# Hybrid trunk layer on one core: sums of squares in two rounded parts, masks made earlier, and the chunks' ends in another order

## The chip, the core and the metric

The kernel runs on one core of a Trainium2 chip. A core has TensorE (PE in the profile, with its weight loads as PEld), VectorE (DVE), ScalarE (ACT), GpSimd (POOL) and SyncE (SP), which here issues nearly all transfers; SBUF holds the working data and PSUM, in eight banks, what TensorE writes. The metric is device time in microseconds (us). The kernel before takes 2840.01 us (median of three runs, 2838.42 to 2840.51).

## The reference

One layer mixes 2048 tokens of width 1024 by three branches and merges them with sigmoid gates. What matters here are the two recurrent branches, in chunks, and their norms:

```python
h = rmsnorm(x, norm_w[l]); proj = einsum('bsd,dc->bsc', h, w_in[l])        # one wide projection
# B: HGRN2, 4 heads of 128: S_t = diag(f_t) S_{t-1} + k_t v_t^T, o_t = S_t^T q_t
y_b = head_rmsnorm(o_b, hgrn_norm_w[l]) * silu(b_z)
# C: gated DeltaNet, 8 value heads of 128, 4 key heads
qc, kc = l2norm(q), l2norm(k)                                              # sums of squares over 128
sol = triangular_solve(eye + m, rhs)                                       # per chunk
e = uc - wc @ state; o = qi @ state + aqk @ e; state = exp(gl) * state + ks^T e
y_c = head_rmsnorm(o_c, gdn_norm_w[l]) * silu(c_z)
merged = sum_i gates_i * (y_i @ w_out_i); x = rmsnorm(x + merged @ w_o, final_norm_w)
```

Both norms need a sum of squares over the 128 channels of a head, for every token.

## The kernel before

All activations lie with channels on partitions and tokens along the free axis. The program has four blocks, with a barrier of all engines between them: `norm_and_transpose`, `project` (projections, convolutions, gates), `recur` (both recurrences, in 16 chunks of 128 tokens) and `merge`. No scheduler moves anything: each engine runs its list in the order in which the code writes it, and semaphores order the engines among each other.

The end of `project`: the last pair of column tiles makes four results in the buffer `ring`, which SP stores (line 713). At its end SP waits until every store has landed (line 754), and only then comes the barrier. POOL makes one 128x128 mask there, `causal`, by `fill_masks`. SP also loads the first chunk's queries and keys (line 747).

The first chunk of `recur`: POOL makes the operands `la_t` of the decays (line 1449), then the masks `upper` and `lower` by `fill_masks` (lines 124 to 152, with `affine_select` at 136), and then multiplies the decays `dec` (line 1459). DVE turns these into `ak`, which goes to DRAM and comes back as the blocks `X` that DVE inverts by substitution; their inverses go through DRAM too, to `T` and `R`.

A chunk `w` of the loop, at its end, on PE: the outputs o of branch C in two groups of four heads (`products_o`, lines 1696 and 1697), the state's increment (`products_ds`, 1710), the norm of C's outputs (`norm_c`, 1723: a matrix of ones times the squares `sqc`), the outputs of branch B (`products_ho`, 1731 and 1732), the second `norm_c`, B's state increment (`products_hds`, 1738), the norms of the keys and queries two chunks on (`norms(v + 1)`, 1546) and the norm of B's outputs (`norm_h`, 1744). The next chunk begins with `turn_v` (1584). These norms are float32 products, each of which shows as two passes in the trace.

ACT makes the squares: `square_c` (1887, from the banks of the outputs) and `square_h` (1909). It also takes logarithm and exponential of the sums (`rstd_c`, 1913 and 1915; `key_norms`, 1819 and 1821; `rstd_h`, 1919 and 1921). POOL makes the squares of keys and queries (line 1444).

DVE at a chunk's end: `weigh_c` twice, `state_c` (2138), `weigh_h` (2121, which waits for `square_h`), `result_c(0)` (2127), `state_h` (2143, which reads the bank HB[1] with B's state increment) and `result_c(1)`. The norm of B on PE is written to the same bank HB[1], so that `norm_h` has two waits:

```python
def norm_h(w):
    wait(pe, w, "hs_done", 4)        # state_h of DVE has read HB[1]
    wait(pe, w, "sqh_ready", 1)      # the squares are there
    mm(HB[1][:], keep["ones"][:], sqh[:], start=True, stop=True).then_inc(sems["m_hn"], 1)
```

Of the kernel before, what the change touches and what calls it, by code (L numbers as in the profile page):

```python
# [16 lines left out]
F32 = mybir.dt.float32  # L17
# [217 lines left out]
def norm_and_transpose(nc, dm, io, keep, h_dram, front):  # L235
# [10 lines left out]
    with ExitStack() as c:  # L246
# [3 lines left out]
        ht = sb("ht", [P, HT, K, P])  # L250
        wsm = sb("wsm", [P, K, 2 * V])
        stat = sb("stat", [P, T, 3])
        small = sb("small", [2 * V, 2, BLK])
# [251 lines left out]
def project(nc, dm, io, keep, front, h_dram, s_dram, y_dram, g_dram):  # L505
# [78 lines left out]
    with ExitStack() as c:  # L584
        sb_ = lambda n, s, d=F32: c.enter_context(nc.sbuf_tensor(n, s, d))
        raw = [front["raw0"], sb_("w_raw", [P, 2, K, P])]
# [6 lines left out]
        ring = sb_("ring", [P, RING, BLK])  # L593
# [20 lines left out]
        out_done = [sem(f"out_done{r}") for r in range(RING)]  # L614
# [61 lines left out]
        with nc.Block() as block:  # L676
            @block.sync
            def _(sp):
# [37 lines left out]
                for p in range(N):  # L716
# [38 lines left out]

            @block.gpsimd
            def _(pool):
# [22 lines left out]
                fill_masks(pool, keep["masks"], masks_set, masks_cut)  # L780
# [50 lines left out]
            def _(act):  # L831
# [108 lines left out]
                for p in range(N):  # L940
# [327 lines left out]
def recur(nc, dm, io, keep, front, lead, s_dram, y_dram):  # L1268
# [18 lines left out]
    with ExitStack() as c:  # L1287
        sb = lambda n, s, d=F32: c.enter_context(nc.sbuf_tensor(n, s, d))
        more_masks = {"upper": sb("upper", [P, LEVELS, P]), "lower": sb("lower", [P, 1, P])}
        masks = {**keep["masks"], **more_masks}  # L1290
        masks_set, masks_cut = (c.enter_context(nc.semaphore("r_" + n)) for n in ("masks_set", "masks_cut"))
# [3 lines left out]
        la_t = sb("la_t", [P, 2, V, P], F32R)  # L1295
        ones_r, later_r = sb("ones_r", [P, P], F32R), sb("later_r", [P, P], F32R)
        db, dec, eg = sb("db", [P, V, P]), sb("dec", [P, V, P]), sb("eg", [P, V, P])
        sq, rn, qkn = front["squares"], sb("rn", [P, 2, Q * P]), sb("qkn", [P, 2, Q * P])
# [4 lines left out]
        qg, ks, r, e = sb("qg", [P, V, P]), sb("ks", [P, V, P]), sb("r", [P, V, P]), sb("e", [P, V, P])  # L1303
        S, sqc = sb("S", [P, V, P]), sb("sqc", [P, V, P])
        yc, yh = sb("yc", [P, 2, V, P]), sb("yh", [P, 2, H, P])
# [3 lines left out]
        vht, kht, sqh, SH = (sb(n, [P, H, P]) for n in ("vht", "kht", "sqh", "SH"))  # L1309
# [5 lines left out]
        def count(**each):  # L1315

            for n, k in each.items():
# [7 lines left out]
              h_exp=8, h_inv=1, e_h=1, e_ready=2, kht_ready=1, sqh_ready=1, sqc_ready=2, rnh_ready=2, rnc_ready=4, x_banked=1, x_ready=1, xt_ready=1)  # L1325
        count(sq_ready=1, la_ready=2, db_ready=1, dm_ready=1, dx_ready=8, qg_ready=1, ks_ready=1, qe_ready=1, ke_ready=1)
# [24 lines left out]
        with nc.Block() as block:  # L1351
            @block.sync
            def _(sp):
# [3 lines left out]
                def load_k(w):  # L1357
                    wait(sp, w - 1, "qkn_ready", 2)
                    wait(sp, w - 1, "sq_ready", 1)
                    sp.dma_start(kin[:], s_dram[of_c:of_c + NK, :, cut(w)].rearrange("t p n -> p t n")).then_inc(k_in, 16)  # L1360
# [39 lines left out]
                def lead_in():  # L1400

                    for u in range(2):
# [34 lines left out]
            def _(pool):  # L1437
# [38 lines left out]
                def decayed_queries(w):  # L1476
                    wait(pool, w, "eg_ready", 2)
                    wait(pool, w - 1, "m_o", 2)
                    tt(heads(qg), free_ap(qkn[:, 0, :], 0, [[P, Q], [0, 2], [1, P]]), heads(eg), ALU.mult).then_inc(sems["qg_ready"], 1)
# [7 lines left out]
                def state_operands(w):  # L1487
                    u = w % 2
                    wait(pool, w, "e_h", 1)
                    wait(pool, w - 1, "m_ho", 1)  # L1490
                    tt(qe[:].rearrange("p (h n) -> p h n", n=P), hin[:, u, QH:QH + H, :], egh[:], ALU.mult).then_inc(sems["qe_ready"], 1)
# [10 lines left out]
                tt(pairs[:], keep["ident"][:], more_masks["upper"][:, 0, :], ALU.add).then_inc(pairs_set, 1)  # L1502
# [4 lines left out]
                for w in range(win):  # L1507
# [19 lines left out]
                    if v < win:  # L1527
                        differences(v, 0)

            @block.tensor  # L1530
            def _(pe):
# [8 lines left out]
                def norms(v):  # L1540
# [4 lines left out]
                    for g in range(2):  # L1545
                        mm(M[g][:], keep["ones"][:], sq[:, g, :], start=True, stop=True).then_inc(sems["m_ssq"], 1)
# [172 lines left out]
                def norm_c(w, g):  # L1719
# [3 lines left out]
                    mm(G[g][:], keep["ones"][:], four(sqc, g), start=True, stop=True).then_inc(sems["m_n"], 1)  # L1723
# [41 lines left out]
                for w in range(win):  # L1765
# [44 lines left out]
            def _(act):  # L1810
                nc.scalar.preload_act_table_set(TABLES)
                fn, eps = nc.scalar.activation, keep["eps"][:, 0:1]
                mean = 1.0 / P / P

# [70 lines left out]
                def square_c(w, g):  # L1885
                    wait(act, w, "m_o", g + 1)
                    fn(four(sqc, g), M[2 + g][:], ACT.Square).then_inc(sems["sqc_ready"], 1)
# [35 lines left out]
                fn(sq[:].rearrange("p a (b n) -> p (a b) n", n=P), kin[:], ACT.Square).then_inc(sems["sq_ready"], 1)  # L1923
# [6 lines left out]
                level_exp(0, 0)  # L1930
                blocks_in(0)
# [9 lines left out]
                for w in range(win):  # L1941
# [25 lines left out]
                    level_exp(w, 7)  # L1967
                    copy_e(w)
# [15 lines left out]
            def _(dve):  # L1984
# [122 lines left out]
                def weigh_c(w):  # L2107
                    u = w % 2
                    if w >= 2:
                        dve.wait_ge(yc_out[u], 16 * (w // 2))  # L2110
                    for g in range(2):
                        wait(dve, w, "sqc_ready", g + 1)
# [3 lines left out]
                def weigh_h(w):  # L2116
# [3 lines left out]
                    wait(dve, w, "sqh_ready", 1)  # L2120
# [46 lines left out]
                dve.wait_ge(masks_cut, 2 * LEVELS + 2)  # L2167
# [60 lines left out]
def merge(nc, dm, io, keep, front, lead, y_dram, g_dram, out):  # L2228
# [8 lines left out]
    with ExitStack() as c:  # L2237
# [6 lines left out]
        gt = sb("gt", [P, 3, BLK])  # L2244
        tmp = sb("tmp", [P, 2, BLK])
        xr = front["rows"]
        fw = sb("fw", [P, dm.d])
# [306 lines left out]
def hybrid_trunk(nc, io, out):  # L2554
# [5 lines left out]
    with ExitStack() as c:  # L2560
# [7 lines left out]
        raw0 = sb("w_raw0", [P, 2, dm.kt, P])  # L2568
        with ExitStack() as f:
            fb = lambda n, s, d: f.enter_context(nc.sbuf_tensor(n, s, d))  # L2570
            front = {"h_high": fb("h_high", [P, 7, dm.kt // 2, BLK], F32R), "h_low": fb("h_low", [P, 7, dm.kt // 2, BLK], F32R),
                     "raw0": raw0, "first": (dm.c_q, dm.c_k), "keys": raw0[:, 0, :, :],
# [30 lines left out]
```

## Time and profile before

| what | value |
|---|---|
| median of three runs | 2840.01 us |
| profiled execution: its own time | 2846.03 us |
| profiled execution: span from first to last instruction | 2844.3 us |
| mean granted TensorE clock (1 is full speed) | 0.982 |
| PE busy over the span | 2730.9 us (96%) |
| DVE, ACT, POOL busy | 1849.3, 1240.7, 1472.0 us |
| `recur`, from the barrier to its last store | 1640.9 to about 2291 us |

The profile is one execution, and a slower one than the three that were timed. Times in it are us from the first instruction. A matmul's duration reaches past the next one's start, because they are pipelined, so what one costs is read from start to start.

### The profile page before, as it was taken

The page shows a single profiled execution, that of the slowest core. Times are in us where ns is not written, and L with a number is a line of the kernel's source. Part 1 is how long each engine was busy: PE and PEld are TensorE (multiplying, and loading weights), DVE is VectorE, ACT ScalarE, POOL GpSimd, SP SyncE. Part 2 cuts the span into 40 slices and gives each one's busy share as a digit, 9 for nine tenths or more (in the row PEclk, how much of TensorE's full clock was granted, in tenths as well). Part 3 has the DMA queues.
Part 4 walks back from the last instruction along what each step waited for, and adds up shares of the span by engine and source line. Part 5 has one row for each costly group of instructions (what it writes and reads, how often), then busy time and mean ns, then how long its engine had stood idle before and what let it go on. Part 6 is the DMA issues. An engine that isn't in the chain of part 4 may idle for free. (4 is left out here: it accounts for less than half of the span.)

```text
span 2844.3 us, 39387 instructions
## 1 busy us (share of the span) xinstructions
PE 2730.9 (96%) x14135; PEld 2287.0 (80%) x14135; DVE 1849.3 (65%) x2902; ACT 1240.7 (44%) x2154; POOL 1472.0 (52%) x1135
## 2 busy tenths in 40 slices
PE   6899999999998999999999969999999989999999
PEld 5788888888886888888888858888888867887887
DVE  6677777772337788887723258887888865454453
ACT  6443434444444434344444335655556543222221
POOL 0555555554445555555544366667776534453541
PEclk9999999999999999999999969999999999999999
DMA  5333333333463333333334356654556557555552
GB/s 173 102 105 97 111 97 96 111 104 99 109 170 116 107 96 112 96 97 111 104 97 111 108 133 154 153 132 123 136 152 154 135 177 233 159 171 175 177 174 77
DMA packets 536937, 366.05 MB, mean 129 GB/s; under 512 B 65462, under 2 KB 469032, under 8 KB 536744
## 3 DMA queue, kind: packets, MB, share of 16 engines
q1 hardware_dynamic: 536744, 363.52, 44.9%
q8 instruction: 115, 1.88, 0.3%
q14 instruction: 78, 0.64, 0.1%
HBM read 251.27 MB, written 112.20 MB: 128 GB/s over the span
## 5 line engine op out<-in xcount | busy, mean ns | idle before, releaser
L765 POOL TENSOR_TENSOR w_low<-w_raw,w_high 128x512 fp32r<-128x512 f32 x480 | 684.7, 1432 | 637.5 <-ACT w_high L841 637.4
L795 PE MATMUL p_x<-h_high,w_high 128*128 128x512 f32 x1280 | 501.1, 392 | 16.9 <-POOL w_low L765 7.5
L795 PE MATMUL p_x<-h_high,w_low 128*128 128x512 f32 x1280 | 500.6, 391 | 0.0
L795 PE MATMUL p_x<-h_low,w_high 128*128 128x512 f32 x1280 | 500.3, 391 | 0.0
L841 ACT ACTIVATE w_high<-w_raw 128x512 fp32r<-128x512 f32 x480 | 296.8, 626 | 245.1 <-PE p_z L795 141.2
L795 PEld LDWEIGHTS p_x<-h_high,w_high 128*128 128x128 f32 x1280 | 241.7, 189 | 69.2 <-POOL w_low L765 7.6
L795 PEld LDWEIGHTS p_x<-h_low,w_high 128*128 128x128 f32 x1280 | 241.9, 189 | 50.5
L795 PEld LDWEIGHTS p_x<-h_high,w_low 128*128 128x128 f32 x1280 | 241.7, 189 | 50.1
L795 PE MATMUL p_z<-h_high,w_high 128*128 128x512 f32 x640 | 249.0, 389 | 0.0
L795 PE MATMUL p_z<-h_high,w_low 128*128 128x512 f32 x640 | 249.0, 389 | 0.0
L795 PE MATMUL p_z<-h_low,w_high 128*128 128x512 f32 x640 | 249.0, 389 | 0.0
L2401 PE MATMUL b_o<-m_yh,m_wo_high 128*128 128x512 f32 x512 | 201.6, 394 | 20.6 <-DVE m_yl_lead L2537 12.5
L2362 POOL TENSOR_TENSOR m_wo_low<-m_wo_raw_lead,m_wo_high 128x512 fp32r<-128x512 f32 x86 | 119.5, 1392 | 179.1 <-ACT m_wo_high L2456 179.1
L1083 DVE TENSOR_TENSOR c_raw<-p_z,u 128x512 f32<-128x512 f32 x72 | 49.7, 691 | 245.2 <-PE p_x L795 188.9
L2401 PE MATMUL b_o<-m_yh,m_wo_low 128*128 128x512 f32 x512 | 200.4, 391 | 0.0
L765 POOL TENSOR_TENSOR w_low<-w_s,w_high 128x512 fp32r<-128x512 f32 x80 | 114.3, 1429 | 98.0 <-ACT w_high L841 97.5
L1099 DVE SCALAR_TENSOR_TENSOR ring<-c_raw,cols,ring 128x512 f32<-128x512 f32 x128 | 143.4, 1120 | 4.6
L1470 POOL TENSOR_TENSOR dx<-hin 128x256 f32<-128x256 f32 x112 | 77.2, 689 | 127.7 <-ACT hx L1854 118.2
L2500 DVE TENSOR_TENSOR m_tmp<-b_o,m_gt 128x512 f32<-128x512 f32 x96 | 65.8, 690 | 118.7 <-PE b_o L2401 95.9
L795 PEld LDWEIGHTS p_z<-h_high,w_high 128*128 128x128 f32 x640 | 120.1, 188 | 25.1 <-DVE c_raw L1083 0.2
L795 PEld LDWEIGHTS p_z<-h_low,w_high 128*128 128x128 f32 x640 | 120.1, 188 | 25.0
L795 PEld LDWEIGHTS p_z<-h_high,w_low 128*128 128x128 f32 x640 | 120.1, 188 | 24.9
(302 smaller groups left out, 6092.3 us busy)
## 6 DMA issues: line engine op xcount, KB each, us to landing
w_raw<-in_w_in_dram SPq DMA_DIRECT2D x160, 512.0 KB, 5.2
branch_scratch<-ring SPq DMA_DIRECT2D x176, 256.0 KB, 5.2
gate_scratch<-ring SPq DMA_DIRECT2D x96, 256.0 KB, 6.1
m_gt<-gate_scratch SPq DMA_DIRECT2D x96, 256.0 KB, 3.9
hin<-branch_scratch SPq DMA_DIRECT2D x16, 1280.0 KB, 11.6
zin<-branch_scratch SPq DMA_DIRECT2D x16, 1024.0 KB, 7.1
m_wo_raw_lead<-in_w_out_c_dram SPq DMA_DIRECT2D x43, 256.0 KB, 3.0
xin<-in_x_dram SPq DMA_DIRECT2D x16, 512.0 KB, 4.2
```

Of the source, the lines that this page charges most:

```text
L765: nc.gpsimd.tensor_tensor(wl[:, j, :, :], place(p, j), wh[:, j, :, :].bitcast(F32), ALU.subtract).then_inc(low, 1)
L795: x = nc.tensor.matmul(to[:], w[:, j, k, :], h[:, j, k, :], start=(opens and k == 0 and a == 0), stop=(k == HK - 1 and a == 2), skip_group ...
L841: fn(wh[:, j, :, :], place(p, j), ACT.Copy).then_inc(high, 1)
L1083: tt(of_unit(p, 1, 1), Z[p % 2][:], u3[:], ALU.add).then_inc(c22, 1)
L1099: link(stt(out, src, w, out, ALU.mult, ALU.add))
L1470: tt(free_ap(dx[:, l % 2, :], 0, halves), left, mid, ALU.subtract)
L2362: tt(wl[:, u % SLOTS, :, :], wraw(u), raw(wh[:, u % SLOTS, :, :]), ALU.subtract).then_inc(w_low, 1)
L2401: x = nc.tensor.matmul(bank, w[:, u % SLOTS, k, :], y(4 * i + k), start=(i < 3 and k == 0 and a == 0), stop=(i != 2 and k == 3 and a == 2))
L2500: tt(to, bank, gt[:, b, :], ALU.mult).then_inc(gated, 1)
```

## The change

Five things are changed.

1. The masks `upper` and `lower` are made at the end of `project` by POOL, in half of a weight buffer (`raw1`) that has no more use there, and the first chunk's squares by ACT in the same block.
2. `project` no longer waits for the last pair's four stores: SP ends its list with their issue, and DVE waits for them before it writes into `ring` (which `recur` now uses for `yc`).
3. Sums of squares are two products in the rounded type float32r in place of one in float32: a rounded square, made by ACT, and the rest, which POOL gets by subtracting the rounded from an exact square. So ACT squares twice, and POOL has three subtractions of 128x512 more in a chunk (`rest_c` twice, `rest_h`); its multiplication for the keys becomes a subtraction of the same shape, and the keys' squares move to ACT.
4. At a chunk's end PE runs `products_ho` ahead of the first `norm_c` and `products_hds` ahead of the second.
5. Buffers move: `ht`, `small`, `la_t`, `r`, `yc`, `gt`, `tmp` and `fw` now lie in `raw1`, `ring` or the lead buffer of `merge`.

PE's list at a chunk's end, before. The banks are g0, g1 (branch C's norms), h0, h1 (branch B), m0 to m3; `w_raw0` holds the keys' squares. The pair L1731, L1732 comes four times.

```order
L1731 MATMUL b_h0<-qe,SH 128x128
L1732 MATMUL b_h0<-A,vht 128x128
L1723 MATMUL b_g1<-sqc,ones 128x512
L1738 MATMUL b_h1<-vht,kht 128x128 x4
L1546 MATMUL b_m0<-w_raw0,ones 128x512
L1546 MATMUL b_m1<-w_raw0,ones 128x512
L1744 MATMUL b_h1<-sqh,ones 128x512
L1584 MATMUL b_m2<-ident,zin 128x128 x4
```

The first `norm_c` (bank g0) stands ahead of these rows. PE's list at the same place now, where `m_yl_lead` holds the keys' squares in two parts:

```order
L1759 MATMUL b_h0<-qe,SH 128x128
L1760 MATMUL b_h0<-A,vht 128x128
L1750 MATMUL b_g0<-sqc,ones_r 128x512
L1751 MATMUL b_g0<-sqc_low,ones_r 128x512
L1766 MATMUL b_h1<-vht,kht 128x128 x4
L1750 MATMUL b_g1<-sqc,ones_r 128x512
L1751 MATMUL b_g1<-sqc_low,ones_r 128x512
L1572 MATMUL b_m0<-m_yl_lead,ones_r 128x512
L1573 MATMUL b_m0<-m_yl_lead,ones_r 128x512
...
L1772 MATMUL b_h1<-sqh,ones_r 128x512
L1773 MATMUL b_h1<-sqh_low,ones_r 128x512
L1611 MATMUL b_m2<-ident,zin 128x128 x4
```

The first norm of branch C now comes behind B's outputs, and each norm is two rows. ACT's list in a chunk, now, from the last level's exponential (`hx`) to the second half of `rstd_c(1)`:

```order
L1891 ACTIVATE hx<-dx 128x512
L1849 ACTIVATE m_yl_lead<-w_raw0 128x1024
L1850 ACTIVATE w_raw0<-w_raw0 128x1024
L1920 ACTIVATE e<-b_g0 128x512
...
L1943 ACTIVATE kht<-b_g1 128x512
L1952 ACTIVATE b_g0<-b_g0,eps 128x512
L1954 ACTIVATE b_g0<-b_g0 128x512
L1947 ACTIVATE sqh<-b_h0 128x512
L1948 ACTIVATE qe<-b_h0 128x512
L1952 ACTIVATE b_g1<-b_g1,eps 128x512
L1954 ACTIVATE b_g1<-b_g1 128x512
```

Two squares of 128x1024 stand ahead of the copy of `e`, and `square_h` (two rows, `sqh` and the exact one in `qe`) still stands behind the first `rstd_c`, whose input is the product that PE now makes later.

The diff, cut to its core:

```diff
@@ project, SP
                 for r in range(RING):
-                    sp.wait_ge(out_done[r], 16 * len([n for n in range(len(results)) if n % RING == r]))
+                    sp.wait_ge(out_done[r], 16 * len([n for n in range(len(results)) if n % RING == r and results[n][0] < N - 1]))
+                    front["out_total"].append(16 * len([n for n in range(len(results)) if n % RING == r]))
@@ project, POOL
-                fill_masks(pool, keep["masks"], masks_set, masks_cut)
+                pool.wait_ge(low, form_no[N - 1, P3])
+                fill_masks(pool, {**keep["masks"], **front["masks"]}, masks_set, masks_cut)
@@ project, ACT
+                    if not more:
+                        act.wait_ge(keys_in, 16)
+                        fn(front["squares"].rearrange("p a (b n) -> p (a b) n", n=P), front["keys"], ACT.Square)
@@ recur, POOL
                 def squares(v):
-                    pool.wait_ge(k_in, 16 * v)
-                    wait(pool, v - 1, "m_ssq", 2)
-                    tt(sq[:].rearrange("p a (b n) -> p (a b) n", n=P), kin[:], kin[:], ALU.mult).then_inc(sems["sq_ready"], 1)
+                    pool.wait_ge(sems["sq_exact"], v)
+                    tt(flat(sq_low), flat(sq), flat(sq_high).bitcast(F32), ALU.subtract).then_inc(sems["sq_ready"], 1)
+                def rest_c(w, g):
+                    wait(pool, w, "sqc_exact", g + 1)
+                    tt(four(sqc_low, g), four(qg, g), four(sqc, g).bitcast(F32), ALU.subtract).then_inc(sems["sqc_ready"], 1)
+                def rest_h(w):
+                    wait(pool, w, "sqh_exact", 1)
+                    tt(flat(sqh_low), qe[:], flat(sqh).bitcast(F32), ALU.subtract).then_inc(sems["sqh_ready"], 1)
                 log_decays(0)
-                fill_masks(pool, more_masks, masks_set, masks_cut)
                 weighted_decays(0)
...
                     if v < win:
                         differences(v, 0)
+                    rest_c(w, 0)
+                    rest_c(w, 1)
+                    rest_h(w)
@@ recur, PE
                 def norm_h(w):
                     wait(pe, w, "hs_done", 4)
                     wait(pe, w, "sqh_ready", 1)
-                    mm(HB[1][:], keep["ones"][:], sqh[:], start=True, stop=True).then_inc(sems["m_hn"], 1)
+                    mm(HB[1][:], ones_r[:], sqh[:], start=True, stop=False)
+                    mm(HB[1][:], ones_r[:], sqh_low[:], start=False, stop=True).then_inc(sems["m_hn"], 1)
...
                     products_ds(w, 0)
+                    products_ho(w)
                     norm_c(w, 0)
-                    products_ho(w)
+                    products_hds(w)
                     norm_c(w, 1)
-                    products_hds(w)
@@ recur, ACT
+                def squares(v):
+                    act.wait_ge(k_in, 16 * v)
+                    wait(act, v - 1, "sq_ready", 1)
+                    wait(act, v - 1, "m_ssq", 2)
+                    keys = kin[:].rearrange("p a n -> p (a n)")
+                    fn(flat(sq_high), keys, ACT.Square)
+                    fn(flat(sq), keys, ACT.Square).then_inc(sems["sq_exact"], 1)
                 def square_h(w):
                     wait(act, w, "m_ho", 1)
-                    fn(sqh[:], HB[0][:], ACT.Square).then_inc(sems["sqh_ready"], 1)
+                    fn(sqh[:], HB[0][:], ACT.Square)
+                    fn(qe[:], HB[0][:].rearrange("p h n -> p (h n)"), ACT.Square).then_inc(sems["sqh_exact"], 1)
...
                     level_exp(w, 7)
+                    if v + 1 < win:
+                        squares(v + 1)
                     copy_e(w)
@@ recur, DVE
                 def weigh_h(w):
...
-                    wait(dve, w, "sqh_ready", 1)
+                    wait(dve, w, "sqh_exact", 1)
```

## Rows read from the trace of the kernel before

**Rows 1.** Busy time by stretch: us, then PE, PEld, DVE, ACT, POOL, granted clock, DMA share, GB/s.

```profile
1640.00:1660.00 20.00, 9.20 (x34) 6.40 (x34) 9.85 (x17) 9.66 (x15) 17.08 (x32) 0.76 0.75 206
1720.00:2282.00 562.00, 549.67 (x4361) 489.40 (x4360) 466.67 (x1306) 329.20 (x629) 379.01 (x346) 0.99 0.57 143
```

**Rows 2.** One line of ACT, once in each chunk: durations, first and last start.

```profile
L1905 ACT ACTIVATE kht<-b_g x16: 597/598/599, 1713.7 to 2281.1; 128x512 f32<-128x512 f32 x16
```

**Rows 3.** Timeline of PE around a chunk's end: start, us, engine, line, operation.

```profile
2023.92 1.02 PE L1723 MATMUL b_g<-sqc,ones 128*128 128x512 f32 x2
...
2025.67 1.88 PE L1546 MATMUL b_m<-w_raw,ones 128*128 128x512 f32 x4
2027.39 1.02 PE L1744 MATMUL b_h<-sqh,ones 128*128 128x512 f32 x2
2028.25 1.04 PE L1584 MATMUL b_m<-ident,zin 128*128 128x128 f32 x8
```

**Rows 4.** Timeline of PE inside the chunk: a rounded product's rows, and products_o.

```profile
2038.75 1.17 PE L1550 MATMUL b_m<-la_t,ones_r 128*128 128x512 f32 x4
2039.76 0.66 PE L1653 MATMUL b_g<-T,ak 128*128 128x64 f32 x5
...
2052.31 0.44 PE L1696 MATMUL b_m<-qg,S 128*128 128x128 f32 x2
```

**Rows 5.** Timeline of ACT at the chunk's end; in brackets the idle time before.

```profile
2022.34 0.66 ACT L1913 ACTIVATE b_g<-b_g,eps 128x512 f32<-128x512 f32 x1 [1.16 <-PE b_g L1723]
...
2024.12 0.60 ACT L1909 ACTIVATE sqh<-b_h 128x512 f32<-128x512 f32 x1 [0.51 <-PE b_h L1732]
```

**Rows 6.** Timeline of DVE at the chunk's end.

```profile
2024.82 0.75 DVE L2121 SCALAR_TENSOR_TENSOR yh<-b_h,head_w,hin 128x512 f32<-128x512 f32 x1 [1.43 <-ACT sqh L1909]
...
2026.08 1.11 DVE L2143 SCALAR_TENSOR_TENSOR SH<-SH,egh,b_h 128x128 f32<-128x128 f32 x4
```

**Rows 7.** Timeline of PE in the last chunk, which has no norms of keys.

```profile
2287.81 1.12 PE L1744 MATMUL b_h<-sqh,ones 128*128 128x512 f32 x2 [1.42 <-DVE SH L2143]
```

**Rows 8.** Timeline of ACT ahead of products_o, and a square of 128x1024.

```profile
1642.24 1.06 ACT L1923 ACTIVATE w_raw<-w_raw 128x1024 f32<-128x1024 f32 x1
...
2049.68 0.63 ACT L1854 ACTIVATE hx<-dx 128x512 f32<-128x512 f32 x1 [0.40 <-POOL dx L1474]
2050.78 0.60 ACT L1883 ACTIVATE e<-b_g 128x512 f32<-128x512 f32 x1 [0.47 <-PE b_g L1681]
```

**Rows 9.** Timeline of POOL: its longest wait in a chunk, and an operation of 128x512.

```profile
2030.50 0.70 POOL L1470 TENSOR_TENSOR dx<-hin 128x256 f32<-128x256 f32 x1 [8.12 <-ACT hx L1854]
...
2053.31 1.27 POOL L1491 TENSOR_TENSOR qe<-hin,egh 128x512 f32<-128x512 f32 x1
```

**Rows 10.** Timeline of PE: first products behind gaps of over 2 us.

```profile
880.06 0.50 PE L795 MATMUL p_x<-h_high,w_high 128*128 128x512 f32 x1 [2.68 <-ACT u L976]
...
2360.84 0.50 PE L2401 MATMUL b_o<-m_yh,m_wo_high 128*128 128x512 f32 x1 [2.23 <-POOL m_wo_low L2362]
...
2374.66 0.50 PE L2401 MATMUL b_o<-m_yh,m_wo_high 128*128 128x512 f32 x1 [2.65 <-POOL m_wo_low L2362]
```

**Rows 11.** Busy time by stretch, as in the first group: behind such gaps.

```profile
881.20:884.60 3.40, 3.40 (x10) 2.68 (x9) 3.40 (x1) 0.34 (x1) 3.40 (x1) 0.52 0.00 0
1683.30:1707.20 23.90, 23.20 (x129) 22.35 (x129) 11.96 (x35) 6.16 (x14) 13.48 (x13) 0.50 0.18 42
2360.90:2372.00 11.10, 11.10 (x48) 8.88 (x48) 6.34 (x6) 2.60 (x3) 4.14 (x3) 1.00 0.84 246
2376.20:2379.60 3.40, 3.40 (x10) 2.69 (x9) 2.95 (x5) 0.55 (x1) 1.36 (x1) 0.51 0.96 220
```

**Rows 12.** Waits of SP's queue at the end of the projections: us, times, longest.

```profile
SPq L754 <- DMA gate_scratch<-ring: 2.6, 1, 2.6
```

**Rows 13.** Timeline of POOL in the first chunk's start.

```profile
1654.74 2.34 POOL L1459 TENSOR_TENSOR dec<-dec,db 128x1024 f32<-128x1024 f32 x1
```

**Rows 14.** Timeline of ACT in the first chunk's start.

```profile
1648.27 1.09 ACT L1829 ACTIVATE dec<-b_m 128x512 f32<-128x512 f32 x2 [0.22 <-PE b_m L1550]
```

More of the change, by code:

```diff
@@ L249, in norm_and_transpose @@
         hraw = sb("hraw", [P, 4, HK, BLK])
-        ht = sb("ht", [P, HT, K, P])
+        ht = front["raw1"]
         wsm = sb("wsm", [P, K, 2 * V])
         stat = sb("stat", [P, T, 3])
-        small = sb("small", [2 * V, 2, BLK])
+        small = front["ring"][0:2 * V, 0:2, :]
         z = sb("z", [P, 6, T * V])
@@ L613, in project @@
         exped, ranged, logged, z_silu = sem("exped"), sem("ranged"), sem("logged"), sem("z_silu")
-        out_done = [sem(f"out_done{r}") for r in range(RING)]
+        out_done = front["out_done"]
         keys_in = sem("keys_in")
@@ L1288, in recur @@
         sb = lambda n, s, d=F32: c.enter_context(nc.sbuf_tensor(n, s, d))
-        more_masks = {"upper": sb("upper", [P, LEVELS, P]), "lower": sb("lower", [P, 1, P])}
-        masks = {**keep["masks"], **more_masks}
-        masks_set, masks_cut = (c.enter_context(nc.semaphore("r_" + n)) for n in ("masks_set", "masks_cut"))
+        masks = {**keep["masks"], **front["masks"]}
         hin, zin, kin = sb("hin", [P, 2, NH, P]), sb("zin", [P, 2, NZ, P]), front["keys"]
@@ L1358, in load_k @@
                     wait(sp, w - 1, "qkn_ready", 2)
-                    wait(sp, w - 1, "sq_ready", 1)
+                    if w > 1:
+                        sp.wait_ge(sems["sq_exact"], w - 1)
                     sp.dma_start(kin[:], s_dram[of_c:of_c + NK, :, cut(w)].rearrange("t p n -> p t n")).then_inc(k_in, 16)
@@ L1400, in lead_in @@
                 def lead_in():
+                    wait(sp, win - 1, "m_gb", 2)
+                    wait(sp, win - 1, "m_ssq", 2)
                     for u in range(2):
@@ L1478, in decayed_queries @@
                     wait(pool, w - 1, "m_o", 2)
+                    wait(pool, w - 1, "sqc_ready", 2)
                     tt(heads(qg), free_ap(qkn[:, 0, :], 0, [[P, Q], [0, 2], [1, P]]), heads(eg), ALU.mult).then_inc(sems["qg_ready"], 1)
@@ L1490, in state_operands @@
                     wait(pool, w - 1, "m_ho", 1)
+                    wait(pool, w - 1, "sqh_ready", 1)
                     tt(qe[:].rearrange("p (h n) -> p h n", n=P), hin[:, u, QH:QH + H, :], egh[:], ALU.mult).then_inc(sems["qe_ready"], 1)
@@ L1501, in _ @@
                 squares(1)
-                tt(pairs[:], keep["ident"][:], more_masks["upper"][:, 0, :], ALU.add).then_inc(pairs_set, 1)
+                tt(pairs[:], keep["ident"][:], masks["upper"][:, 0, :], ALU.add).then_inc(pairs_set, 1)
                 differences(0, 1)
@@ L1545, in norms @@
                     for g in range(2):
-                        mm(M[g][:], keep["ones"][:], sq[:, g, :], start=True, stop=True).then_inc(sems["m_ssq"], 1)
+                        if v == 0:
+                            mm(M[g][:], keep["ones"][:], sq[:, g, :], start=True, stop=True).then_inc(sems["m_ssq"], 1)
+                        else:
+                            mm(M[g][:], ones_r[:], sq_high[:, g, :], start=True, stop=False)
+                            mm(M[g][:], ones_r[:], sq_low[:, g, :], start=False, stop=True).then_inc(sems["m_ssq"], 1)
                 def sum_parts(bank, which, g):
@@ L1722, in norm_c @@
                         wait(pe, w, "kht_ready", 1)
-                    mm(G[g][:], keep["ones"][:], four(sqc, g), start=True, stop=True).then_inc(sems["m_n"], 1)
+                    mm(G[g][:], ones_r[:], four(sqc, g), start=True, stop=False)
+                    mm(G[g][:], ones_r[:], four(sqc_low, g), start=False, stop=True).then_inc(sems["m_n"], 1)
                 def products_ho(w):
@@ L1886, in square_c @@
                     wait(act, w, "m_o", g + 1)
-                    fn(four(sqc, g), M[2 + g][:], ACT.Square).then_inc(sems["sqc_ready"], 1)
+                    fn(four(sqc, g), M[2 + g][:], ACT.Square)
+                    fn(four(qg, g), M[2 + g][:], ACT.Square).then_inc(sems["sqc_exact"], 1)
                 def blocks_in(v):
@@ L1930, in _ @@
                 level_exp(0, 0)
+                squares(1)
                 blocks_in(0)
@@ L2108, in weigh_c @@
                     u = w % 2
+                    if w < 2:
+                        for k in (2 * u, 2 * u + 1):
+                            dve.wait_ge(front["out_done"][k], front["out_total"][k])
                     if w >= 2:
@@ L2111, in weigh_c @@
                     for g in range(2):
[L2112 removed]
+                        wait(dve, w, "sqc_exact", g + 1)
                         stt(yc[:, u, 4 * g:4 * g + 4, :], M[2 + g][:], hw[:, 1:2], zin[:, u, V + 4 * g:V + 4 * g + 4, :], ALU.mult,
@@ L2568, in hybrid_trunk @@
         raw0 = sb("w_raw0", [P, 2, dm.kt, P])
+        raw1, ring = sb("w_raw1", [P, 2, dm.kt, P]), sb("ring", [P, 4, BLK])
+        out_done = [c.enter_context(nc.semaphore(f"p_out_done{r}")) for r in range(4)]
         with ExitStack() as f:
@@ L2571, in hybrid_trunk @@
             front = {"h_high": fb("h_high", [P, 7, dm.kt // 2, BLK], F32R), "h_low": fb("h_low", [P, 7, dm.kt // 2, BLK], F32R),
-                     "raw0": raw0, "first": (dm.c_q, dm.c_k), "keys": raw0[:, 0, :, :],
+                     "raw0": raw0, "first": (dm.c_q, dm.c_k), "keys": raw0[:, 0, :, :], "raw1": raw1, "ring": ring,
+                     "masks": {"upper": raw1[:, 0, 0:LEVELS, :], "lower": raw1[:, 0, LEVELS:LEVELS + 1, :]},
+                     "out_done": out_done, "out_total": [],
                      "squares": raw0[:, 1, :, :].rearrange("p (a b) n -> p a (b n)", a=2),
```

29 lines of the change are left out of this document (15 added, 14 removed).

## The prediction, as it was put on record

> **What bounds the kernel now.** I first read the busy time by stretch [rows 1]. Through the chunks PE is busy for 549.67 of 562 us (98%) at a clock of 0.99, and the first 20 us of the recurrence show PE at 9.2 us: two stages with different limits. One ACT line that comes once in a chunk gives the period, (2281.1 - 1713.7) / 15 = 37.8 us [rows 2]. Sixteen chunks make some 600 of the 2844 us; the change leaves the projections (but for their last few us) and the merge as they are.
>
> Next I read the timelines of the engines side by side at a chunk's end. PE has no idle time there, so a shorter product looks like time won. But the second thing to see is how close the other limit lies. B's outputs are all issued at 2023.92 (call this point E) [rows 3]. From there PE has work until 2027.39, when norm_h starts. Norm_h also waits for DVE's state_h, and that ends at 2026.08 + 1.11 = 2027.19 [rows 6], 0.2 us sooner. The last chunk proves it: it has no norms of keys, PE comes 1.72 us sooner, and it idles 1.42 us for state_h [rows 7]. So at norm_h two paths end together: PE's work, and the path of B's squares through ACT and DVE. Shortening the first alone gives next to nothing.
>
> **The change part by part.**
>
> *Cheaper norms on PE.* A float32 norm costs 2028.25 - 2027.39 = 0.86 us [rows 3]. Four rounded products with the same ones take 2039.76 - 2038.75 = 1.01 us, so a pair takes 0.5 [rows 4]. Five norms in a chunk: 5 x 0.36 = 1.8 us less work on PE.
>
> *The path of B's squares.* Before: square_h runs at E + 0.2 to E + 0.8 [rows 5], weigh_h starts at E + 0.9, state_h at E + 2.16 and is done at E + 3.27 [rows 6]. Now PE puts a norm_c between, and ACT still has the first rstd_c ahead of square_h. The pair of norm_c is issued in 0.5 us; its end reaches ACT at about E + 0.7 (before, 2022.34 was 0.2 us behind the point at which the pair's issue ended). Rstd_c holds ACT for 1.2 us (2022.34 to 2024.12 less 0.51 idle) [rows 5], so square_h starts at E + 1.9. It is two squares now, 0.5 us from one start to the next and 0.6 for the second: done at E + 3.0, not E + 0.8. DVE's three steps keep their 2.4 us: state_h is done at E + 5.5. POOL's subtraction for B (a row of that shape takes 1.27 us [rows 9]) is ready at E + 4.4 and hides behind that.
>
> PE meanwhile has 0.5 + 0.89 + 0.5 + 1.0 = 2.9 us of work (norm_c, the increment, norm_c, two norms; 0.89 is 2025.67 - 2023.92 - 0.86), comes to norm_h at E + 2.9 and stands still until E + 5.5: a stall of 2.6 us where there was none. The next chunk's turn_v starts at E + 6.0 where it was E + 4.33, 1.7 us later; E itself comes 0.86 sooner, since one norm_c moved behind it. Net +0.84 us in each chunk. Behind the stalled norm_h on PE stand turn_v and the whole next chunk. ACT runs on: rstd_c, key_norms and the next chunk's first exponentials end about when the later PE wants them, so they add nothing; if they were slower by over 0.5 us, they would decide.
>
> *The keys' squares on ACT.* They stand ahead of copy_e, for which products_o wait. The last exponential starts at 2049.68, and two squares of 1.06 us each [rows 8], overlapping a little, hold ACT until 2052.1. The copy of e then ends at 2052.7 and products_o start at 2052.75, not 2052.31 [rows 4]: +0.44 us in each of 14 chunks. From below this is 0, if the squares slip into the 0.47 us that ACT idles there and PE is late; from above it is 1.3 (copy_e's start, 2050.78, moved to 2052.1). I take the value from the rows.
>
> *POOL.* Three subtractions of 1.27 us more in each chunk. They fall into a wait of 8.12 us for the next exponentials [rows 9], and are hidden; without that cover it would be 3.8 us in each chunk. Queued behind the wait for B's squares are a difference and the next chunk's decayed queries, wanted over 10 us later.
>
> *Sum for the chunks:* 14 x (0.84 + 0.44) = 17.9, the fifteenth boundary 0.9 (no keys' squares there), and the last chunk's tail 1.0 (2.2 us later at norm_h, less 0.36 and 0.86): +19.8 us. Bounds: 15 x -1.8 = -27 if the path through ACT and DVE costs nothing, and 15 x 2.6 = +39 if the copy of e costs its 1.3 and ACT's list half a us more.
>
> *The start.* SP's last wait for stores is 2.6 us [rows 12] and goes: -2.6, since nothing else is late there (ACT's square and POOL's masks come in while PE still multiplies). Behind POOL's masks its first multiplication of the decays starts at 1654.74 [rows 13]. Without them it waits for ACT's exponentials, done at 1648.27 + 1.09 = 1649.36 [rows 14]: -5.4. What feeds on them goes through DRAM, and the DMA engines are 75% busy in that stretch [rows 1]; I take -4.1, with bounds -5.4 and 0. Together -6.7.
>
> *The clock.* A stall of 2.6 us may cost more than itself. Gaps on PE of 2.68 and 2.65 us [rows 10] were each followed, within 2 us, by a stretch of 3.4 us at 0.51 or 0.52, which is 1.2 GHz; behind one of 2.23 us the clock stayed at 1.00 [rows 10, 11]. The forecast stall lies next to the two that cost the clock. Such a stretch costs half of 3.4, 1.7 us, where PE sets the pace. I take 8 of 15 chunks: +13.6. Bounds: 0, and 15 stretches plus one that does not end, as that of 1683 to 1707, which costs 12 us [rows 11].
>
> Sum: 19.8 - 6.7 + 13.6 = +26.7. The profiled execution took 2846.03 us, 6.0 more than the median; its sum is 2872.7, and from the median it is 2840.0 + 26.7, about 2866.
>
> **The rivals.**
>
> *The clock stays up.* All as above without the 13.6: 2853 us. For it: the gap of 2.23 us. Against it: both gaps of over 2.6. The Trainium skill (TensorE: Matmul & The Clock Gate, section HAM oscillation) gives a rule for how long PE may idle before the clock falls, and by it a stall of this size would pass; by that rule, this rival. The trace does not agree, since it shows the fall behind 2.65 us.
>
> *Faster: PE's saving comes through.* If state_h did not end last at norm_h, each chunk would give back 1.8 us: -27 - 6.7, about 2806. It decides once B's squares reach DVE by E + 0.4, so that state_h is done at E + 2.9. For it: PE is 98% busy. Against it: the last chunk's idle 1.42 us, and that square_h now has rstd_c ahead of it.
>
> *Faster: the start's clock.* From 1683 to 1707 the clock is at 0.50 [rows 11]. If the shorter start kept it up, 12 us would go; with half the tail's cost (+10) and the start's -6.7 that is 2831. Nothing in the rows says that the gaps there close.
>
> *The low clock holds on.* Three chunks whose low stretch runs on through the small products, 12 us each: 2853 + 36 = 2889.
>
> **How the numbers follow.** Forecast 0.50 (its own range 2858 to 2878), clock stays up 0.25, saving comes through 0.05, start's clock 0.09, low clock holds on 0.11. A measurement of this kernel can tell 0.2%, 5.7 us: same is 2834.3 to 2845.7. The lower fringe of the clock-stays case and the upper one of the start's clock make 0.08 for same; the saving and the rest of the start's clock 0.12 for faster; 0.80 for slower. The range leaves out the saving, most of the start's clock and the end of the low clock: 2840 to 2888.
>
> **What would show it.** In the profile after: PE idle before norm_h (now L1772) of about 2.6 us in each chunk, released by DVE's state_h; ACT's square_h behind the first rstd_c; products_o waiting about 0.4 us for the copy of e; a period of about 39 us, or 40 where a stretch at 1.2 GHz follows; POOL's masks gone from the recurrence, and its first multiplication of the decays about 8 us sooner. The forecast is wrong if the stall before norm_h is under 1.5 us or falls on another engine's account, and the clock term is wrong if the granted clock through the chunks stays at 0.98 or more.

## The result: 1.24% slower

The changed kernel takes 2879.07 us (median of 4 runs, 2874.5 to 2882.47); the kernel before took 2840.26 us (4 runs, 2838.42 to 2849.88). The ratio, with its 95% interval, is 1.0124 (1.0101 to 1.0147). It is not simply the quotient of the two medians, here or in the experiments. The forecast was 2866 us within 2840 to 2888, slower with a chance of 0.80.

The busy time by stretch of the changed kernel, against [rows 1] (columns as there: us, then PE, PEld, DVE, ACT, POOL, granted clock, DMA share, GB/s):

```profile
1640.00:1660.00 20.00, 10.29 (x38) 7.13 (x38) 10.74 (x21) 10.14 (x18) 10.92 (x10) 0.76 0.95 258
1720.00:2318.00 598.00, 546.02 (x4371) 505.68 (x4369) 477.05 (x1308) 368.31 (x695) 446.38 (x391) 0.96 0.52 133
```

PE was busy 549.67 of 562 us; now it is busy for less, 546.02 us, in 598. So PE has not got more work: it waits, and part of the time it runs slowly (clock 0.96, before 0.99). The line that comes once in a chunk, against [rows 2]:

```profile
L1943 ACT ACTIVATE kht<-b_g x16: 595/596/597, 1710.8 to 2315.6; 128x512 f32<-128x512 f32 x16
```

The first of these lines comes 2.9 us sooner (1713.7 before), and the mean period is (2315.6 - 1710.8) / 15 = 40.3 us, not 37.8: +37.4 us over the 15 periods. From the last of them to the end of the span it was 563.2 us (2844.3 - 2281.1) and is 562.6. The spans differ by 2878.2 - 2844.3 = 33.9 us, which is -2.9 + 37.4 - 0.6.

Now a chunk's end, PE's timeline, against [rows 3, 7]. The first norm_c (line 1750) stands where products_ho are all issued, so E is 1997.98:

```profile
1997.98 0.47 PE L1750 MATMUL b_g<-sqc,ones_r 128*128 128x512 f32 x1
...
2000.56 0.39 PE L1573 MATMUL b_m<-m_yl_lead,ones_r 128*128 128x512 f32 x1
2003.53 0.50 PE L1772 MATMUL b_h<-sqh,ones_r 128*128 128x512 f32 x1 [2.58 <-DVE SH L2188]
2003.86 0.39 PE L1773 MATMUL b_h<-sqh_low,ones_r 128*128 128x512 f32 x1
2004.09 1.36 PE L1611 MATMUL b_m<-ident,zin 128*128 128x128 f32 x8
```

The bracket is the idle time before the row and what ended it: PE stands still for 2.58 us ahead of norm_h, until DVE has made the new state SH. ACT's and DVE's timelines at the same place show why, against [rows 5, 6]:

```profile
1998.72 0.66 ACT L1952 ACTIVATE b_g<-b_g,eps 128x512 f32<-128x512 f32 x1 [2.22 <-PE b_g L1751]
1999.41 0.58 ACT L1954 ACTIVATE b_g<-b_g 128x512 f32<-128x512 f32 x1
1999.91 0.59 ACT L1947 ACTIVATE sqh<-b_h 128x512 fp32r<-128x512 f32 x1
2000.38 0.60 ACT L1948 ACTIVATE qe<-b_h 128x512 f32<-128x512 f32 x1
```

```profile
2001.09 0.75 DVE L2166 SCALAR_TENSOR_TENSOR yh<-b_h,head_w,hin 128x512 f32<-128x512 f32 x1 [2.22 <-ACT qe L1948]
2001.76 0.68 DVE L2172 TENSOR_TENSOR ring<-ring,b_g 128x512 f32<-128x512 f32 x1
2002.35 1.12 DVE L2188 SCALAR_TENSOR_TENSOR SH<-SH,egh,b_h 128x128 f32<-128x128 f32 x4
```

ACT idles for 2.22 us, then takes the first rstd_c (1952, 1954), and only behind it the two squares of B. DVE idles 2.22 us until they are there. Between weigh_h (2166) and state_h (2188) stands result_c (2172), which is ready by then.

Each of the 15 periods has such a stall. Behind one of them the clock did not fall:

```profile
2125.95 0.50 PE L1772 MATMUL b_h<-sqh,ones_r 128*128 128x512 f32 x1 [2.56 <-DVE SH L2188]
```

The granted clock behind the stall at 2003.53 (2004.6 on), behind this one (2126.6 on), and, last, in the first chunk's start, against [rows 11]:

```profile
2004.60:2008.00 3.40, 3.40 (x12) 2.86 (x11) 2.69 (x5) 3.20 (x7) 3.37 (x3) 0.51 1.16 310
...
2126.60:2130.00 3.40, 3.40 (x26) 3.19 (x24) 2.27 (x4) 3.37 (x7) 3.40 (x3) 1.00 1.12 305
...
1677.20:1704.30 27.10, 26.39 (x143) 25.55 (x143) 11.95 (x35) 8.33 (x16) 14.06 (x12) 0.50 0.18 44
```

In the same 3.4 us PE got through 12 matmul records in the one and 26 in the other. Of the 15 periods 14 have such a stretch at 1.2 GHz, right behind the stall. The one without has a period of 39.14 us, where its neighbours have 40.8 and 40.9. Thirteen of the fifteen stalls last 2.50 to 2.58 us; the other two, of 2.94 and 3.49 us, were followed by the low clock too.

### The profile page after: what moved, and what is told of

Its sections match the earlier page's. It is cut to its first block and busy times, and to the rows that moved or that the text cites. A ratio compares the mean times of both kernels' runs of the same rounds, so it can differ in the third digit from the quotient of the medians.

```text
span 2878.2 us, 39514 instructions
## 1 busy us (share of the span) xinstructions
PE 2724.6 (95%) x14135; PEld 2304.6 (80%) x14135; DVE 1852.8 (64%) x2902; ACT 1287.9 (45%) x2232; POOL 1545.0 (54%) x1183
## 5 line engine op out<-in xcount | busy, mean ns | idle before, releaser
L2544 DVE TENSOR_TENSOR w_raw<-b_o,ring 128x512 f32<-128x512 f32 x96 | 65.9, 691 | 118.4 <-PE b_o L2445 96.4
L2445 PEld LDWEIGHTS b_o<-m_yh,m_wo_high 128*128 128x128 f32 x512 | 96.8, 189 | 42.8 <-issue 13.2
## 6 DMA issues: line engine op xcount, KB each, us to landing
hin<-branch_scratch SPq DMA_DIRECT2D x16, 1280.0 KB, 10.9
```

The source lines that it names most:

```text
L2445: x = nc.tensor.matmul(bank, w[:, u % SLOTS, k, :], y(4 * i + k), start=(i < 3 and k == 0 and a == 0), stop=(i != 2 and k == 3 and a == 2))
L2544: tt(to, bank, gt[:, b, :], ALU.mult).then_inc(gated, 1)
```

## The experiments

Each kernel is the changed one with the edit shown (cut to what matters), unless it is said otherwise. A time is a median; the ratio is to the kernel before, run on the same chip, whose medians there were 2841.74 us (experiments 1 to 4), 2842.59 (5 to 8) and 2842.39 (9 to 11).

**1. Useless work in the stall.** It tells whether the low clock comes from the stall.

```diff
+ def fill(w):
+     wait(pe, w, "t1c_ready", 1)
+     for _ in range(9):
+         mm(M[2][:], ones_r[:], four(sqc, 0), start=True, stop=True)
...
  norms(v + 1)
+ fill(w)
  norm_h(w)
```

> In the stall of about 2.5 us ahead of norm_h, TensorE makes nine products that nobody reads, so it is not idle there; everything else is the changed kernel. Theory (the stall lets the clock fall to 1.2 GHz behind it, and that costs about 1.65 us a chunk in 13 of 14 chunks): the gap ahead of norm_h shrinks under 0.5 us, the granted clock through the chunks is 0.98 or more, the chunk's period is about 39.1 us, and the time is about 2856 us. Rival (the low clock comes from something else, for instance from the rounded products): the clock through the chunks stays at 0.96, the period at 40.7, the time at 2879 us or above.

Measured: 2854.86 us, ratio 1.0056 [1.0041, 1.0071]. The filled stall on PE, and the stretch over the chunks:

```profile
1986.35 2.20 PE L1772 MATMUL b_m<-sqc,ones_r 128*128 128x512 f32 x9
1989.08 0.50 PE L1777 MATMUL b_h<-sqh,ones_r 128*128 128x512 f32 x1 [0.54 <-DVE SH L2194]
```

```profile
1720.00:2290.00 570.00, 544.60 (x4443) 504.27 (x4442) 469.84 (x1296) 363.06 (x688) 443.32 (x388) 1.00 0.54 138
```

No period has a low stretch, and most last 39.1 us: 24 us come back by the medians (some 19 by the two ratios) for 2.2 us of work in a chunk that nobody reads. Norm_h still starts when SH is done, so the gain in the chunks is the clock's alone. The theory holds: the idle PE, not the rounded products, brings the clock down. But a stall does not always do so: the last period has no fill and a stall of 3.48 us, and there the clock stayed up.

**2 and 3. What makes the stall.** In 2 PE's order at the chunk's end is that of before; in 3 ACT squares B ahead of the first rstd_c.

```diff
  # 2, PE                    # 3, ACT
- products_ho(w)            - rstd_c(w, 0)
  norm_c(w, 0)                square_h(w)
+ products_ho(w)            + rstd_c(w, 0)
- products_hds(w)             rstd_c(w, 1)
  norm_c(w, 1)
+ products_hds(w)
```

> Only TensorE's new order at a chunk's end is undone (norm_c, products_ho, norm_c, products_hds as before); rounded products and all else stay. Theory (the end's order put norm_h too early after products_ho, so it waits 2.5 us and the clock falls): the stall ahead of norm_h is about 1.4 us, the clock stays up, the period is about 37.8 us, the time about 2838 us. Rival (the extra work of the rounding on ScalarE and GpSimd sets the pace): 2870 us or above.

> ScalarE squares h ahead of the first rstd_c instead of behind it; all else is the changed kernel. Theory (norm_h waits for ScalarE's square_h and, right behind, for VectorE's state_h, both queued behind the chain of the first rstd_c): the stall falls to about 1.35 us, the clock stays up, the period is about 37.8 us, the time 2838 to 2840 us. Rival (the work that the rounding adds sets the pace): 2870 us or above.

Measured: 2 takes 2841.66 us, 1.0004 [0.9986, 1.0022]; 3 takes 2843.05 us, 1.0010 [1.0001, 1.0019]. Norm_h on PE, in 2 and in 3:

```profile
1981.46 0.50 PE L1772 MATMUL b_h<-sqh,ones_r 128*128 128x512 f32 x1 [1.37 <-DVE SH L2188]
```

```profile
2025.16 0.50 PE L1772 MATMUL b_h<-sqh,ones_r 128*128 128x512 f32 x1 [1.44 <-DVE SH L2188]
```

Either edit nearly halves the stall; the undisturbed period is 38.0 and 38.1 us. The clock stays up through the periods in 2 (no low stretch) and falls in three of those of 3. All the work of the rounding is still in both, so it does not set the pace. But neither beats the kernel before: PE's 1.8 us go into the stall that is left (1.4 us) and the wait for e (0.4, experiment 6).

**4 and 5. The rounding undone.** Both have sums of squares as single float32 products and the keys' squares by GpSimd; 4 keeps the new order at the chunk's end, 5 undoes that too (so the masks, the first squares, the stores and the moved buffers are left of the change).

```diff
  # 4 and 5: norm_h; norm_c and norms likewise
- mm(HB[1][:], ones_r[:], sqh[:], start=True, stop=False)
- mm(HB[1][:], ones_r[:], sqh_low[:], start=False, stop=True).then_inc(sems["m_hn"], 1)
+ mm(HB[1][:], keep["ones"][:], sqh[:], start=True, stop=True).then_inc(sems["m_hn"], 1)
...
  # 5 alone: PE's order as in experiment 2
```

> The rounding is undone (sums of squares as single float32 products, the keys' squares by GpSimd alone as before, no differences), the new order at the chunk's end is kept, as are the masks and the stores. Theory (order, not rounding, makes the loss): the longer products shorten the stall to about 1.1 us, the clock stays up, a chunk costs 1.1 us more than before (38.8 us), the time is about 2853 us; if the clock falls behind the stall all the same, about 2875 us. Rival (the rounding is the cost): about 2837 us.

> Rounding and the new order at the chunk's end are both undone; what stays of the change is the masks and first squares in the projections and the last stores under the first chunk. Theory: the chunks have their period of before (37.7 us) and the first keys come 2.9 to 6.7 us earlier: 2833 to 2838 us; the low clock ahead of the first chunk (about 1680 to 1705) stays. Rival (that part of the change gains nothing or costs): 2840 us or above.

Measured: 4 takes 2850.13 us, 1.0034 [1.0019, 1.0049], with a stall of 0.88 us and 38.8 us a chunk; 5 takes 2836.47 us, 0.9951 [0.9923, 0.9980], with 37.7 us a chunk. So the order alone costs 1.1 us a chunk, as forecast, and the start's part of the change, alone, is a gain: 6 us by the medians, and 6 to 22 by the interval of the ratio. In the profile of 5 the copy to kht of the first chunk comes at 1707.7, 6.0 us sooner than before.

**6. The keys' squares behind copy_e.**

```diff
  # ACT                      # POOL
- squares(v + 1)           - squares(v + 1)
  copy_e(w)                  state_operands(w)
+ squares(v + 1)             differences(v, 0)
                           + squares(v + 1)
```

> ScalarE squares the next keys behind copy_e instead of ahead of it, and GpSimd takes their difference later; all else is the changed kernel. Theory (products_o waits for e, and the squares ahead of it cost 0.44 us a chunk): about 6 us less than the changed kernel, 2873 us; the stall ahead of norm_h and the low clock behind it stay. Rival (e isn't waited for): no change, 2879 us.

Measured: 2864.17 us, 1.0059 [1.0033, 1.0085], 9 us less than expected. In the changed kernel ACT has the squares (1849, 1850) ahead of e (1920), and PE waits for e, against [rows 4, 8]:

```profile
2027.17 0.63 ACT L1891 ACTIVATE hx<-dx 128x512 f32<-128x512 f32 x1 [0.40 <-POOL dx L1485]
2027.71 1.04 ACT L1849 ACTIVATE m_yl_lead<-w_raw 128x1024 fp32r<-128x1024 f32 x1
2028.66 1.04 ACT L1850 ACTIVATE w_raw<-w_raw 128x1024 f32<-128x1024 f32 x1
2029.72 1.08 ACT L1920 ACTIVATE e<-b_g 128x512 f32<-128x512 f32 x2
```

```profile
2030.37 0.49 PE L1723 MATMUL b_m<-qg,S 128*128 128x128 f32 x2 [0.43 <-ACT e L1920]
```

With the squares behind, this wait is gone, and the periods fall to 38.5 (from 39.1) without and 40.2 (from 40.8) with a low stretch: 0.65 us a chunk, where 0.44 was expected. Most of the rest is the clock. The stall ahead of norm_h is unchanged, but only 8 of 15 periods have a low stretch, in this profile, which is that of the fastest of the ten runs. A stall without one, and two stretches behind such stalls, of this kernel:

```profile
1832.42 0.50 PE L1773 MATMUL b_h<-sqh,ones_r 128*128 128x512 f32 x1 [2.57 <-DVE SH L2189]
```

```profile
1793.30:1796.60 3.30, 3.30 (x12) 2.86 (x11) 2.49 (x4) 3.25 (x7) 3.30 (x3) 0.50 1.18 306
1833.20:1836.60 3.40, 3.40 (x26) 3.19 (x24) 2.40 (x4) 3.37 (x7) 3.40 (x3) 1.00 1.16 308
```

**7 and 8. Everything that norm_h waits for put ahead.** In 7 square_h goes ahead of the first rstd_c and DVE's state_h ahead of the first result_c; 8 has besides the squares behind copy_e, as in experiment 6 on both engines, and the next chunk's first exponential ahead of square_h.

```diff
  # 7 and 8, ACT             # 7 and 8, DVE            # 8 alone, ACT
- rstd_c(w, 0)             - result_c(w, 0)          + level_exp(v, 0)
  square_h(w)                state_h(w)                square_h(w)
+ rstd_c(w, 0)             + result_c(w, 0)            ...
                                                       key_norms(v + 1)
                                                     - level_exp(v, 0)
```

> Both that norm_h waits for is put ahead: ScalarE's square_h goes ahead of the first rstd_c, VectorE's state_h ahead of the first result_c. Theory: the stall ahead of norm_h is about 0.3 us, but the next chunk's start then waits for ScalarE's list (the keys' norms, the decays' exponentials, the copy of v): period about 37.9 us, 2840 us. If only state_h had set the pace: period 36.3 us, 2818 us.

> Square_h and state_h ahead as in the run with both, the keys' squares behind copy_e, and the first exponential of the decays ahead of square_h on ScalarE. Theory: the stall is about 0.3 us, ScalarE's list is no longer last at the next chunk's start, the clock stays up, the period is about 36.4 us and the time about 2818 us, under both kernels. Rival (another wait takes its place): period 37.7 us, about 2837 us.

Measured: 7 takes 2841.30 us, 0.9973 [0.9944, 1.0002], 38.1 us a chunk; 8 takes 2831.73 us, 0.9939 [0.9914, 0.9965], 37.2 us a chunk. What is left at the next chunk's start: PE's wait in 7 from 1757 to 2250 (total in us, times, longest), and its rows in one chunk of 8:

```profile
PE b_m L1621 <- ACT rn L1856: 8.8, 13, 0.8
```

```profile
1979.29 0.50 PE L1773 MATMUL b_h<-sqh,ones_r 128*128 128x512 f32 x1 [0.34 <-DVE SH L2189]
1981.59 1.99 PE L1622 MATMUL b_m<-S,qkn 128*128 128x256 f32 x8 [0.70 <-ACT rn L1857]
```

Both show that the next limit lies close behind: with the stall down to 0.3 us, PE waits 0.7 us for rn, the keys' norms on ACT. I had put that wait on ACT's list but not into the number for 8. It has the size of what is missing between 37.2 and the expected 36.4 us, but it is not the whole reason: experiment 11 takes it away, and gains nothing. Two periods of 8 also have a low stretch, and last 39.8 and 40.4 us. 8 is faster than both kernels: its median is 10.9 us under the kernel before. Experiment 5, the start alone, is 6.1 us under it.

**9 to 11. What the parts are worth once nothing is late.** 9 is experiment 8 without the rounding, 10 is 8 with PE's order of before, 11 is 8 with the keys' norms between the two rstd_c.

```diff
  # 10, PE: as in experiment 2
  # 11, ACT
  rstd_c(w, 0)
+ if v + 1 < win:
+     key_norms(v + 1)
  rstd_c(w, 1)
- if v + 1 < win:
-     key_norms(v + 1)
```

> As the run that put square_h, state_h and the first exponential of the decays ahead, but without the rounding: sums of squares as single float32 products, the keys' squares by GpSimd. Theory (with the tail no longer last, TensorE's own work sets the period, and the rounding's saving comes through): the exact kernel with the new order had 38.8 us a chunk with 0.88 us of stall; without the stall 37.9 us, so about 2838 us, some 7 to 10 us above the rounded one (37.2 us, 2832 us). Rival (the gain came from the list's order alone): 37.2 us or less, 2828 us or less.

> As the run with square_h, state_h, the exponential and the squares moved (37.2 us a chunk, 2832 us), but TensorE's order at the chunk's end is that of before. Theory (the new order only brought norm_h nearer to what it waits for; once nothing is late there, it is worth nothing): stall under 0.3 us, 36.9 to 37.2 us a chunk, 2828 to 2832 us. Rival (the new order gives VectorE its inputs sooner and so has a worth of its own): 37.7 us or above, 2839 us or above.

> As the run with everything moved ahead (2832 us), and ScalarE makes the next keys' norms between the two rstd_c instead of behind both. Theory (TensorE's products of S wait 0.7 us for those norms): that wait goes, 36.6 us a chunk, about 2823 us. Rival (the second rstd_c is 2.6 us later, so VectorE's second result_c and the next keys behind it are late): 38 us or above, 2843 us or above.

Measured: 9 takes 2834.26 us, 0.9965 [0.9951, 0.9979], 37.7 us a chunk; 10 takes 2835.64 us, 0.9981 [0.9962, 1.0000], 37.7 us; 11 takes 2838.22 us, 0.9977 [0.9958, 0.9997]. PE through the chunks, in 9 and in 8:

```profile
1720.00:2270.00 550.00, 539.10 (x4322) 482.48 (x4321) 460.31 (x1294) 323.68 (x618) 370.00 (x344) 1.00 0.57 143
```

```profile
1720.00:2270.00 550.00, 524.63 (x4330) 487.16 (x4330) 487.29 (x1297) 365.42 (x689) 443.10 (x388) 0.99 0.57 144
```

With float32 products PE is busy 98% of the time, with the rounded ones 95%. So the rounding does take work off PE, about 1 us a chunk by these rows (14.5 us in 550, though the low stretches of 8 count as busy), but only 0.5 us of it shows in the period (37.67 against 37.21); the rest turns into waits. Experiment 9 lies between its two forecasts (37.9 and 37.2 us), and the intervals of 8 and 9 overlap, so the rounding's gain is read from the periods of one profile each and not from the times. My expectation for 10 was wrong: I expected 36.9 to 37.2 us a chunk, and it has 37.7, as its rival had it. The stall in it is 0.78 us, against 0.34 in 8. Once square_h stands first on ACT, the new order is worth 0.4 to 0.5 us a chunk; I read this as the effect of products_ho, whose output square_h reads, coming ahead of the norms. It is the same edit that lost 1.1 us in experiment 4, where ACT had rstd_c in between. In 11 the wait for rn is gone as the theory said, but the undisturbed period is 37.5 to 38.1 us, no better than 37.2, and four of the periods have a low stretch; it is neither of the two times expected. The wait has moved: in most chunks PE stands twice, for 0.54 and 0.24 us, ahead of products of the decays (line 1578), until DVE is done with another step (line 2089). This is PE's longest wait from 1757 to 2250 in 11: total in us, times, longest.

```profile
PE b_m L1578 <- DVE w_raw L2089: 9.9, 26, 0.6
```

In 8 no such wait shows.

## Why the prediction was nearly right

*The stall: right in place, cause and size.* The prediction gave, from E: square_h starts at 1.9, is done at 3.0, PE reaches norm_h at 2.9, state_h is done at 5.5, a stall of 2.6, turn_v at 6.0. The rows above give 1.93, 3.00, 2.97 (2000.56 + 0.39), 5.49, 2.58 and 6.11. Experiments 2, 3 and 7 take the cause apart.

*The chunks' terms: the stall right, the wait for e too small, the sum right in part by luck.* The 15 periods grew by 37.4 us. The 14 low stretches make 14 x 1.65 = 23.1 of it (40.8 against 39.14). The profile of before has one slow period of 41.6 us, 3.9 more than its neighbours, with its clock low from 1970 on:

```profile
1970.00:1976.80 6.80, 6.50 (x31) 6.32 (x31) 4.17 (x16) 1.82 (x3) 6.80 (x6) 0.50 0.01 2
```

What is left is 37.4 + 3.9 - 23.1 = 18.2 us, where the prediction had 18.8 (19.8 less the tail's 1.0). That is closer than its terms. An undisturbed period grew from 37.69 to 39.14 us, by 1.45, where 0.84 + 0.44 = 1.28 was forecast. The stall's part fits: from E to turn_v it is 1.78 us more (6.11 against 4.33), less the 0.86 by which E comes sooner. The e term does not: products_o start 3.20 us behind the last exponential (2030.37 - 2027.17) where it was 2.63 (2052.31 - 2049.68), so 0.57, and experiment 6 took back 0.65. The two squares hold ACT until 2.53 us behind that start, not 2.42, and the wait of 0.43 in PE's row is counted from the modelled end of the product before, so that it can show less than was lost. The sum came out all the same, mainly because several periods of before, at full clock, are 0.1 to 0.5 us longer than 37.69, and the last period grew by less than forecast.

*The clock: the term that was mis-sized.* The price was right, 1.65 us where 1.7 was taken. The count was not: "8 of 15 chunks" was a guess between 0 and 15, and it was 14. With the slow period of before, that is +19.2 us net, not +13.6. The Trainium skill (TensorE: Matmul & The Clock Gate, section HAM oscillation) tells how long PE may idle before the clock falls, and a stall of this size would pass by it. The traces do not agree: stalls of 2.49 to 2.58 us were followed by the low clock in 12 of 13 periods here and in 6 of 13 of experiment 6. Experiment 1 shows that the stall causes it.

*The start: half of what was forecast, in this profile.* POOL's first multiplication of the decays is 7.6 us sooner (about 8 were forecast), against [rows 13]:

```profile
1647.13 2.35 POOL L1470 TENSOR_TENSOR dec<-dec,db 128x1024 f32<-128x1024 f32 x1 [3.79 <-ACT dec L1866]
```

The first copy to kht is only 2.9 us sooner, not 6.7. In the eleven other kernels, whose start is the same but for the first squares, it comes at 1707.0 to 1711.0, so 2.7 to 6.7 us sooner; the profiled run lies near the lower end. Before that line the clock is at 0.50 for 27.1 us, where it was 23.9. In all thirteen profiles the line comes 6.3 to 7.2 us behind the end of that low stretch, so what the start gains goes with when the clock rises; which of the two sets the other is not shown. The start's clock did not improve, as the prediction said; why one run's low stretch differs from another's stays open.

*The sum.* Forecast 18.8 + 13.6 - 6.7 + 1.0 = +26.7; measured 18.2 + 19.2 - 2.9 - 0.6 = +33.9 between the profiled runs. The medians differ by 38.8 us (2879.07 - 2840.26): the profiled run of before was 5.8 us above that median, that of after 0.8. The tail's +1.0 did not come: in the last chunk norm_h does start 7.9 us behind the copy to kht where it was 6.7, but the rest of the span made up for that and 0.6 more; where, was not looked into.

*The rivals.* "The clock stays up" gave 2853 us, and experiment 1, in which it does, takes 2854.86: the rest of the sum came within some 2 us, with the luck told above. "PE's saving comes through" gave 2806 us if state_h did not end last. In experiments 7 and 8 state_h ends only 0.3 us after PE gets there, and PE meets the next wait, of 0.7 us, right behind; that price was too good.

## What to carry to other kernels

Where an engine is 98% busy and its work is to be cut, ask first which other path ends at the same instruction, and by how much it is earlier: here 0.2 us, so that the 1.8 us saved became waits even in the old order (experiment 2). Before a step is moved ahead on one engine (products_ho), look at what the engine that reads it has queued ahead: the same edit cost 1.1 us a chunk with rstd_c ahead of square_h and gained 0.4 to 0.5 with square_h first. And a new stall of TensorE is to be priced with the clock behind it: here some 2.6 us of idle time brought a further 1.65 us in 14 of 15 chunks, in experiment 6 in 8 of 15.

## What the runs showed of the hardware

Equal stalls had unequal sequels: behind stalls of 2.49 to 2.58 us the clock fell in 12 of 13 periods of the changed kernel, and in experiment 6, with periods 0.65 us shorter, in only 6 of 13. The length of the stall does not tell one kind from the other: behind 3.48 us, in the last period of experiment 1, the clock stayed up, and behind 2.36 us, in that of experiment 3, it fell. No run was made to find out what does. Low stretches also come without such a stall, in experiments 3, 7, 8 and 11. In this one of 11 PE was busy for all of it and had idled for no more than 0.6 us at a time in the 20 us before it:

```profile
1817.80:1824.60 6.80, 6.80 (x36) 6.80 (x36) 4.01 (x13) 3.04 (x5) 5.79 (x6) 0.56 0.01 2
```

What brings these on was not tried. A second thing: in experiment 8 a DVE operation took 2.32 us that took 0.69 in experiment 7. Here is the DVE row in 7, then the one in 8, and POOL's in 8 at the same time:

```profile
1988.67 0.69 DVE L2096 TENSOR_TENSOR kql<-hin,hx_inv 128x512 f32<-128x512 f32 x1 [2.36 <-ACT hx_inv L1880]
```

```profile
1865.86 2.32 DVE L2097 TENSOR_TENSOR kql<-hin,hx_inv 128x512 f32<-128x512 f32 x1
```

```profile
1865.28 2.35 POOL L1491 TENSOR_TENSOR qg<-qkn,eg 128x1024 f32<-128x1024 f32 x1
```

DVE starts 0.58 us behind POOL and ends 0.55 us behind it (1868.18 and 1867.63), about what it needs by itself. So it seems to stand until POOL is done. That agrees with what the Trainium skill says (SBUF — State Buffer, section SBUF: two separate sides): the two share a pair of ports, and whoever starts first holds it for the whole instruction, also against a DVE operation with two inputs in SBUF, where POOL's reads SBUF, as this one does. No cost shows here: in 7 DVE idled 2.36 us at that place, waiting for ACT, and in 8 it waits inside the instruction, which makes DVE's busy time look larger (487.29 us in the row of 8 above).
